# No pieces of the first gated stage inside the last gather phase: all four gated stages run alike

**Profiler page.** The page is one execution under the profiler, slowest core; times in us unless marked ns, Lnnn a source line. Parts: engine busy times, 40 slices in busy tenths (PEclk is TensorE's granted clock), DMA queues, the critical chain, the costliest instruction groups (busy, mean ns, idle before and its releaser), DMA issues.

```text
span 3241.8 us, 29811 instructions
## 1 busy us (share of the span) xinstructions
PE 2922.1 (90%) x10184; PEld 1647.9 (51%) x10184; DVE 1717.8 (53%) x3855; ACT 828.0 (26%) x2068; POOL 1211.6 (37%) x1117
## 2 busy tenths in 40 slices
PE   9689887888888888959868998999999999999998
PEld 4344333343333443423323667777676775644675
DVE  4675755757557575556654332232565762211574
ACT  3232212222222222212211231121342442121242
POOL 1386776767767677666663000000000001100000
PEclk9898999989999899989999999999999999999999
DMA  7899999999999899999997436564653653333561
GB/s 235 327 389 343 403 404 405 375 357 402 400 404 400 344 399 395 398 394 395 369 358 272 145 115 148 137 147 130 206 196 107 218 198 105 130 130 134 200 204 65
DMA packets 436209, 882.00 MB, mean 272 GB/s; under 512 B 54411, under 2 KB 219051, under 8 KB 435932
## 3 DMA queue, kind: packets, MB, share of 16 engines
q0 software_dynamic: 150112, 547.27, 43.5%
q1 hardware_dynamic: 282864, 332.52, 31.3%
q10 hardware_dynamic: 3084, 0.31, 0.1%
HBM read 878.85 MB, written 1.16 MB: 271 GB/s over the span
## 4 chain that ended last, share of the span: by engine, by line
PE 61%; DMA 13%; POOL 9%; DVE 7%; issue 7%; ACT 2%; SPq 1%; another core or an unknown queue 1%; POOLq 0%; DVEq 0%; ACTq 0%
PE pb L1320 12%; PE pb L1222 12%; DMA arena<-in_peer_v,arena 7%; PE pb L720 6%; PE pb L580 6%; PE pb L1402 5%; PE pb L1527 5%; POOL arena L3520 4%; DMA arena<-in_peer_u,arena 4%; POOL arena L3507 4%; PE pb L1539 3%; PE pb L1372 2%; PE pb L599 2%; DVE arena L2289 2%; PE pb L793 1%
## 5 line engine op out<-in xcount | busy, mean ns | idle before, releaser
L1222 PE MATMUL pb<-arena,hT 128*128 128x512 f32 x2016 | 980.4, 622 | 188.1 <-DMA arena<-in_peer_v,arena 124.2
L1222 PEld LDWEIGHTS pb<-arena,hT 128*128 128x128 f32 x2016 | 373.9, 196 | 720.1 <-issue 679.2
L2289 DVE CUSTOM_DVE_ANT_0 arena<-arena,xn 128x1024 f32<-128x1024 f32 x410 | 501.7, 1232 | 339.3 <-DMA arena<-in_peer_u,arena 295.8
L3520 POOL DMA_INDIRECT arena<-in_peer_v,arena x512 | 552.9, 1080 | 269.2 <-issue 134.3
L3507 POOL DMA_INDIRECT arena<-in_peer_u,arena x512 | 566.2, 1106 | 202.4 <-issue 147.0
L3430 POOL TENSOR_TENSOR st<-st,mhalf 128x1 f32<-128x1 f32 (+1 forms) x46 | 36.2, 787 | 1477.2 <-DVE st L1796 1198.2
L720 PE MATMUL pb<-arena,hT 128*128 128x512 f32 x752 | 345.3, 601 | 17.4 <-issue 8.6
L1320 PE MATMUL pb<-arena 128*128 128x256 f32 x1280 | 287.0, 381 | 4.5 <-ACT arena L3201 3.2
L1320 PEld LDWEIGHTS pb<-arena 128*128 128x128 f32 x1280 | 243.3, 191 | 43.2 <-issue 9.9
L720 PEld LDWEIGHTS pb<-arena,hT 128*128 128x128 f32 x752 | 140.7, 192 | 187.6 <-issue 174.5
L1320 PE MATMUL pb<-arena,hT 128*128 128x256 f32 x960 | 225.0, 385 | 10.2 <-DMA arena<-in_ffn_w_up 8.1
(11 more groups left out here) (382 smaller groups left out, 2936.5 us busy)
## 6 DMA issues: line engine op xcount, KB each, us to landing
arena<-in_w_in SPq DMA_DIRECT2D x48, 1024.0 KB
arena<-in_ffn_w_gate SPq DMA_DIRECT2D x44, 1024.0 KB, 30.3
arena<-in_ffn_w_up SPq DMA_DIRECT2D x44, 1024.0 KB, 28.5
arena<-in_ffn_w_down SPq DMA_DIRECT2D x44, 1024.0 KB, 10.1
arena<-in_attn_w_in SPq DMA_DIRECT2D x72, 512.0 KB
arena<-in_peer_w_q SPq DMA_DIRECT2D x32, 1024.0 KB
arena<-in_ret_w_in SPq DMA_DIRECT2D x16, 2048.0 KB
arena<-in_w_out SPq DMA_DIRECT2D x16, 1024.0 KB
```

The lines of the kernel that those rows point to most:

```text
L1222: ins = nc.tensor.matmul(pb[:, 2 * t + half, :], diag[:, n % DIAGS, :], vrow[:, n % RING, half * CH:(half + 1) * CH], start=n % PICKS == 0 ...
L2289: V.tensor_tensor_reduce(out=row, in0=row, in1=xn[:, n // PICKS % NT, :] if n < first else pflat[:, 0:D], scale=1.0, scalar=0.0, op0=ALU.m ...
L3520: G.indirect_dma_start(out=vrow[:, n % RING, :], out_offset=None, in_=table_v, in_offset=bass.IndirectOffsetOnAxis(ap=eid[:, u % 4, k:k + ...
```

**Timings so far.**

- median of three runs: 3248.58 us
- profiled execution, its own time / span: 3243.64 us / 3241.8 us
- PE busy: 2922.1 us (90%)
- DVE busy: 1717.8 us (53%)
- ACT busy: 828.0 us (26%)
- POOL busy: 1211.6 us (37%)
- DMA moved, mean: 882.00 MB, 272 GB/s
- chain that ended last: PE / DMA / POOL / DVE: 61% / 13% / 9% / 7%
- mean granted TensorE clock: 0.967 of full speed

**Task.**

```python
def peer_block(args):                     # per token: 8 heads x 16 picks = 128 experts
    ub = jnp.take(u, eb, axis=0)
    hb = jax.nn.gelu(jnp.einsum('tkd,td->tk', ub, xb), approximate=False)
    vb = jnp.take(v, eb, axis=0)
    return jnp.einsum('tk,tkd->td', gb * hb, vb)
...
def swiglu(h, w_gate, w_up, w_down):      # D 1024, D_FF 2816
    return (jax.nn.silu(h @ w_gate) * (h @ w_up)) @ w_down

def second_block(x, ...):
    for i in range(DEPTH):
        h = swiglu(rms_norm(x, g[0]), ffn_w_gate[i, 0], ffn_w_up[i, 0], ffn_w_down[i, 0])
        x = x + 0.5 * rms_norm(h, g[1])
        ...                               # dilated attention (i = 0) or retention (i = 1)
        h = swiglu(rms_norm(x, g[4]), ffn_w_gate[i, 1], ffn_w_up[i, 1], ffn_w_down[i, 1])
        x = x + 0.5 * rms_norm(h, g[5])
```

**Change tried.** The work of `early` on the four pieces goes, with its buffers, semaphores and the plain down products; only the normalisation of tile 0 stays in the last phase. The first gated stage takes the path of the other three (`by_tile`, then the loop with `first_pass`, then `second_passes`), for all 11 pieces. The weights of pieces 0 and 1 are requested when one but the last `u` row has been used, the rest once the first block is done.

```diff
 # TensorE
             def early():
-                yield "columns"
-                ...
-                yield from halves_of(0)
-                yield from halves_of(1)
-                yield "turn0"
-                piece_turn(0, 0)
-                for j in range(2, EARLY):
-                    yield from halves_of(j)
-                    ...
+                return ()
...
-                follow = by_tile() if started[0] else after_early()
-                started[0] = True
-                for j in range(follow, NPIECE):
+                for j in range(by_tile(), NPIECE):
                     opening(j)
                     mixing(j)
                     closing(j)
-                    if begin == 0:
-                        first_pass(j - 1)
-                    elif j < NPIECE - 2:
-                        down(j - 1)
-                if begin:
-                    down(NPIECE - 3)
-                    turn(NPIECE - 1)
-                    last_downs()
-                else:
-                    turn(NPIECE - 1)
-                    first_pass(NPIECE - 1)
-                    second_passes()
+                    first_pass(j - 1)
+                turn(NPIECE - 1)
+                first_pass(NPIECE - 1)
+                second_passes()
 # VectorE
                 yield "early"
                 rows.append(gains_row())
                 pre_norm(0)
-                for j in range(EARLY):
-                    yield f"mul{j}"
-                    piece_hidden(j)
...
                 added(STAGES - 1)
+                told().then_inc(first_block_done, 1)
 # ScalarE
+                if stage_of:
+                    norm()
+                else:
+                    act.wait_ge(first_block_done, 1)
+                columns(0)
+                first(0)
+                columns(1)
+                ...
 # the queue of weight loads
-                if (l, s) == (0, 0):
-                    for j in range(2):
-                        gates(j)
-                    sp.wait_ge(took[0], acted(STAGES - 1, "s3"))
-                    for j in range(2, EARLY):
-                        ...                      # gate and up weights of pieces 2, 3 into the extra buffers
-                    for j in range(NPIECE):
-                        for i in {2: (EARLY, EARLY + 1)}.get(j, (j,) if j > EARLY + 1 else ()):
-                            gates(i)
-                        down(j)
-                    return
+                if stages_done[0] == 0:
+                    sp.wait_ge(u_used, STAGES * PICKS - 1)
                 for j in range(2):
                     gates(j)
-                sp.wait_ge(pe_dve, mark["sums"][2 * stages_done[0] - 1])
+                if stages_done[0] == 0:
+                    sp.wait_ge(first_block_done, 1)
+                else:
+                    sp.wait_ge(pe_dve, mark["sums"][2 * stages_done[0] - 1])
                 for j in range(2, NPIECE + 1):
                     if j < NPIECE:
                         gates(j)
```

More of the change, by code:

```diff
@@ L50 @@
 RING = 6
-EARLY = 4
 DIAGS = 8
@@ L186 @@
     "sm3": 89, "stats": 95, "stats2": 96, "o0a": 101, "o1a": 104, "sum2": 104, "normed2": 107, "hT2": 109,
-    "tokens": 19, "final": 20, "pre": 24, "early": 28, "mul0": 50, "mul1": 61, "mul2": 74, "mul3": 87}
+    "tokens": 19, "final": 20, "pre": 24, "early": 28}
 ACT_AT = {
@@ L193 @@
     "qt1": 128, "q2b": 129, "qs1": 131, "qt2": 134, "q3b": 136, "qs2": 137, "qt3": 138, "qs3": 140,
[1 row of a table removed]
+    "tokens": 20}
 PE_AT = {
@@ L345, in program @@
         rt = sS.rearrange("p a m s -> p (a m s)")[:, 0:4 * 16 * ROT].rearrange("p (a b e) -> p a b e", a=4, b=16)
-        extra = part(EARLY - 2, SLOT, at=natural)
-        hiddenT = part(EARLY, 2, SEQ)
-        gated = part(2, FP)
         aN = part(2, SEQ, at=natural)
@@ L405, in program @@
         w_free = [sem("weights_free_0"), sem("weights_free_1")]
-        wd_ready = [sem(f"down_weights_ready_{s}") for s in range(3)]
-        wd_free = [sem(f"down_weights_free_{s}") for s in range(3)]
+        first_block_done = sem("first_block_done")
         near_ready, far_ready = sem("near_column_differences_ready"), sem("far_column_differences_ready")
@@ L442, in program @@
         exp_ready, gel_ready, wgt_ready = sem("exponentials_ready"), sem("gelu_ready"), sem("pick_weights_ready")
-        extra_ready = [sem(f"extra_weights_ready_{s}") for s in range(EARLY - 2)]
         bias_ready = [sem("bias_ready_0"), sem("bias_ready_1")]
@@ L617, in first_values @@
                     spent[0] = next_slot()
-            sums, filledwd = Tally(), [Tally(), Tally(), Tally()]
+            sums = Tally()
             def tile_summed(ins):
@@ L1225, in weighted_row @@
                 ins.then_inc(v_used, 1)
[L1227 to L1255, removed]
@@ L1257, in early @@
-            def early():
-                yield "columns"
[L1260 to L1274, removed]
-                    else:
[L1276 to L1279, removed]
-                yield from halves_of(0)
-                yield from halves_of(1)
-                yield "turn0"
-                piece_turn(0, 0)
-                for j in range(2, EARLY):
-                    yield from halves_of(j)
[L1287 to L1290, removed]
@@ L1302, in swiglu @@
             def swiglu():
-                begin = 0 if started[0] else EARLY
-                z0 = summed_pieces[0] - begin
-                summed_pieces[0] += NPIECE - begin
+                z0 = summed_pieces[0]
+                summed_pieces[0] += NPIECE
                 y = 4 * stages_mixed[0]
@@ L1340, in mixing @@
                     z = z0 + j
-                    if j == begin:
+                    if j == 0:
                         pe.wait_ge(rows_combined, y + 2)
@@ L1366, in turn @@
                     ins.then_inc(turned_back, 1)
[L1368 to L1398, removed]
+                stage_of = y // 4
                 v0 = stage_of * NPIECE
@@ L1439, in second_passes @@
                     tile_summed(ins)
-                def after_early():
-                    for j in range(2):
[L1444 to L1467, removed]
-                    for j in range(2, EARLY):
-                        pe.wait_ge(wd_ready[j % 3], filledwd[j % 3].add(16))
-                        if j == EARLY - 1:
-                            pe.wait_ge(act_pe, from_act.add(2 * EARLY))
-                        down_of(j, range(NT), hiddenT[:, j]).then_inc(wd_free[j % 3], 1)
-                        if j == 2:
-                            closing(EARLY)
-                    return EARLY + 1
                 def by_tile():
@@ L1483, in by_tile @@
                     opening(1, between=lambda: tile_to_columns(1))
-                    mark["tile1"].append(given[0].n)
+                    mark.setdefault("tile1", []).append(given[0].n)
                     columns_copied()
@@ L2323, in pre_norm @@
                                        op0=ALU.mult, op1=ALU.mult).then_inc(dve_pe, 1)
-            def piece_hidden(j):
-                dve.wait_ge(act_dve, from_act.add(1))
-                V.tensor_tensor(gated[:, j % 2, :], gated[:, j % 2, :], pb[:, 7 - 2 * (j % 2), SEQ:2 * SEQ],
-                                ALU.mult).then_inc(dve_pe, 1)
             def early():
@@ L2493, in swiglu @@
             def swiglu(last=False, next_swiglu=False):
-                begin = EARLY if rows else 0
-                z0 = pieces_done[0] - begin
-                pieces_done[0] += NPIECE - begin
+                z0 = pieces_done[0]
+                pieces_done[0] += NPIECE
                 y = 4 * stages_mixed[0]
@@ L2506, in swiglu @@
                     rows.clear()
-                    for j in range(EARLY - 1):
-                        piece_hidden(j)
-                    dve.wait_ge(took[0], mark["tile1"][0] + 2)
-                    row_sums(y)
-                    near_differences(0)
-                    piece_hidden(EARLY - 1)
                 else:
                     norm()
-                    if not differences_done[0]:
-                        near_differences(z0)
-                    differences_done[0] = False
-                    dve.wait_ge(took[0], mark["tile1"][stages_mixed[0] - 1] + 2)
-                    row_sums(y)
-                far_difference(z0 + begin, 0)
-                far_difference(z0 + begin, 1)
-                add_pairs(z0 + begin)
-                near_differences(z0 + begin + 1)
-                add_shared(z0 + begin)
-                stage_of = stages_mixed[0] - 2
+                if not differences_done[0]:
+                    near_differences(z0)
+                differences_done[0] = False
+                dve.wait_ge(took[0], mark["tile1"][stages_mixed[0] - 1] + 2)
+                row_sums(y)
+                far_difference(z0, 0)
+                far_difference(z0, 1)
+                add_pairs(z0)
+                near_differences(z0 + 1)
+                add_shared(z0)
+                stage_of = stages_mixed[0] - 1
```

(137 more changed lines are left out.)

**Forecast.** The prediction took row loads, not TensorE, to pace the last gather phase. Its terms, -20 + 7 + 12 + 2 = +1 us, meant no change: 3249 us, range 3232 to 3267.

**Outcome.** Change in run time: +0.36%.

The changed kernel takes 3263.35 us (median of 25 runs, 3246.64 to 3271.09), the kernel before 3250.03 us (25 runs beside it). The ratio is 1.0036, with a 95% interval of 1.0024 to 1.0048: about 12 us slower.

The account below looks back on a forecast made before the run.

Parts of the forecast that it names:

- The stage: First gated stage, behind the last gather phase: from 196.6 us to some 209 us, 12 us more.
- The early products: Early products on TensorE in the last gather phase: they go too, but that is idle time there.
- The tail: End of the last gather phase: weights of two pieces, 4.2 MB, load beside the last v rows, 7 us later.
- The phase without its 10.49 MB: Last gather phase without these weights: 17 us less at 366 GB/s, 26 us less at 396; 20 us taken off.
- The last sums: End of the gated stage: they end in one tile's tail before the next norm, perhaps 2 us more.
- The strongest way to slower: Last gather phase: head picking and load issue pace it, removed bytes free nothing; +21 us, 3270 us; over 0.5% slower 0.18.

**Why the prediction was about right, and which term was not.**

The forecast was no change, 3249 us with a range of 3232 to 3267; measured were 3263 us, 0.36% more. The sum was +1 us, of four terms, where about 12 us were measured: one term was taken more than twice too large, and it is the width of the range, not the sum, that holds the result. The main cause of the slowdown is that the first gated stage takes 12 us more of TensorE behind the last gather phase, with little won inside that phase to pay for it: from the first row load of the phase to the last row it took 419.6 us and takes 421.7.

**The stage, predicted 12 us longer: right.** From the last weighted row to the next stage's second transposes it took 204.3 us and takes 216.6. TensorE is busy for 194.2 us of the one and 205.5 us of the other, so this is work, not waiting. Doing the kernel before's early work of four pieces behind the last row made this stretch 232.5 us (and the kernel 24 us slower, 17 to 31): 28.2 us of work had been hidden in the phase, and the changed kernel, with seven products for eight in all pieces, is 15.9 us below that.

**The early products cost nothing in the phase, predicted: right, within some 5 us.** With 28 of their 32 matmuls left out the kernel before took 1.0006 of its time (0.9986 to 1.0025).

**The tail, predicted 7 us longer by bytes at 396 GB/s: right.** From `u` load 496 to the last row it is 87.1 and 86.1 us in the two traces with 4.2 MB of weights in it, and 77.4 to 82.5 us (mean 80.6) in the five without: 6.0 us. From the last `u` load, closer to the request, it is 41.9 and 44.7 us against a mean of 36.2 us: 7.1 us. Both queues together moved about 390 GB/s in the tail. The Trainium skill (DMA: Bandwidth & Descriptors, Issuing engines are not separate DMA queues) says that transfers of all issuing engines run on the same 16 DMA engines and interleave; by that rule the traces agree, since the rows slow down when the weights come, from one about every 1.28 us to one about every 1.70 us.

**The phase without its 10.49 MB, predicted 20 us shorter (17 at 366 GB/s, 26 at 396): this step failed.** From `u` load 384 (counted from 0, the first of the last gather phase) to load 432 the stretch is 157.3 us before and 148.8 us after. Over the traces it is 157.5 us on average with all ten weight loads in it (154.7 to 159.5, four traces) and 150.2 us with none (148.8 and 151.5): 7.3 us. With the ten loads put back into the changed kernel, unread, it was 159.5 us, and the kernel went from 1.0036 to 1.0073 of the time before (12 us, by the intervals 3 to 21). So the loads do cost there, but by the traces a third of what was predicted. Even that may be too much: from load 432 to the last `u` load (number 511) the traces with the ten loads ahead are the shorter ones, by 4.8 us on average, and why is open. Such stretches scatter by 4.5 to 9.4 us in code that no edit touched, so by the traces the phase's gain is some 3 to 7 us.

The mistake was to read "the DMA engines are full" as "every byte delays a row". The row loads have gaps of their own. For some 8 to 9 us around 1400 us GpSimd, which issues them, waits for VectorE (9.0 us before, 8.1 us after), which is busy with the picking of experts and a norm; further waits of up to 4.0 us before and 4.4 us after follow. Before, the engines moved 395 GB/s through that pause, 3.40 MB of rows that had fallen behind and 0.94 MB of weights, so a part of the rows' delay was made up for there. After, the same pause stands half empty (173 GB/s, then 273). With only 4.2 MB of weights in the stretch, asked for at its head, the part from load 394 to load 432 was 2.8 us over the changed kernel's, where all ten loads put back cost 8.0 us: about in step with the bytes, in one trace each. Taking the later stretch's 366 GB/s as the rate without weights also hid that this stretch has waits which that one lacks: it now runs at 355.

**The last sums, predicted 2 us longer: nothing of it showed.** From the end of the last sums to the second transposes it is 7.9 us after and 7.7 us before.

With the measured terms, -7.3 + 6.0 + 12.3 = +11.0 us, close to the 12 of the ratio (8 to 16 by its interval). That closeness is partly luck, since the sum leaves out the 4.8 us by which the later stretch was longer. The strongest way to slower, that the removed bytes free nothing (+21 us), was wrong in size but had the right reason: the picking on VectorE held up the issue of rows for a part of the phase.

Why load 384 comes up to 19 us earlier or later from trace to trace, in code that no edit touched, stays open; a single pair of spans says little here about a change of 12 us.

**What to carry to other kernels.**

A saturated DMA view shows that the bytes fit, not that they delay anything: before bytes are priced at the full rate, look for the moments in which the paced stream itself stops, since such a pause can take up the delay that the bytes cause, and their removal then wins less than their time (here 3 to 7 us for 20 predicted). Work on an engine that doesn't set the pace of one stage costs its whole length once it is moved to the stage where that engine sets the end (28 us of that stage here), and a cheaper form of the same work may not pay for the move. Where runs scatter by 0.3%, compare marks from the first thing that the change touches, not spans.

**What the runs showed of the hardware that wasn't expected.**

While row loads and weight loads were both under way, the DMA engines took one packet of the one for each packet of the other: 938 and 937 packets in the 11 us of the pause before, 1270 and 1270 from 1735 to 1750 us in the changed kernel's tail. The weights' packets hold 1 KB and most of the rows' 4 KB, so weights got about a fifth of the bytes (0.94 of 4.34 MB, 1.28 of 5.92 MB), and rows moved at some 310 GB/s, where with rows alone (1450 to 1480 us before) it was some 410.

With the weights of two pieces asked for only behind the block (from 1753.8 us), the first product came at 1762.3 us and the second piece's at 1770.8 us, 17.0 us for both, where 4.2 MB at 396 GB/s are 10.6 us. The DMA view of that kernel from 1754 to 1771 us shows why: the start is slow, and 1.05 MB of gains for the next norms load beside the weights.

```profile
GB/s 0 12 75 111 267 381 386 386 390 361 347 347 347 347 349 347 349 347 347 352 349 347 393 390 386 398 405 393 395 386 347 354 354 347 347 349 347 200 2 0
...
q1 hardware_dynamic: 4160, 4.19, 77.6%
q0 software_dynamic: 288, 1.05, 16.0%
```

TensorE's granted clock was lower in the phase than behind it (0.92 to 0.97 of full speed in most of the stretches above, 0.98 in the stage). In the stretch where the changed kernel's GpSimd waits, TensorE was busy for 4.59 of 10 us and the granted clock was 0.73 of full speed (2.4 GHz). Nothing waited for TensorE there, as VectorE, busy for 9.79 of the 10 us, held GpSimd up.
